# Working every second pair of weight slots in mirrored order (low matmuls first) in a float32 transformer kernel

### What does this kernel compute?

```python
for i in range(DEPTH):                       # DEPTH = 2
    sh1, sc1, g1, sh2, sc2, g2 = adaln(c, w_ada[i], b_ada[i])      # silu(c) @ w_ada + b
    hl = modulate(rmsnorm(xl), sh1, sc1)
    if i % 2 == 0:                           # layer 0: differential attention
        yl = (hl @ w_qkv -> q, k, v; rope; 8 heads x 2; keys also from the context) @ w_o
    else:                                    # layer 1: gated short convolution
        gb, gc, xv = split(hl @ w_in)
        yl = (gb * dwconv3(gc * xv, conv_w)) @ w_out
    xl = xl + g1 * yl
    u = dwconv3(modulate(rmsnorm(xl), sh2, sc2) @ w_up, conv_w)    # 2048 -> 2 x 5632
    g, v = split(u)
    xl = xl + g2 * ((silu(g) * v) @ w_down)                        # 5632 -> 2048
return rmsnorm(xl, final_gain)
```

### Which lines change?

Slots 0 and 1 are worked as before: high, high, low, low. Slots 2 and 3 are worked in mirrored order: low 2, low 3, high 2, high 3, all of it issued in the place of unit 3; in the place of unit 2 PE issues nothing. `w_used` of slots 2 and 3 is now added to by the last high matmul of the slot. The number of matmuls, their operands and the banks stay; `q`, the plain slabs and the first two slabs of `o` are as before. The diff:

```diff
@@ -1938,14 +1938,15 @@
                         ada_reduce(2)
 
 
-            def high(slot, bank, src, tile, n_tiles, is_first):
+            def high(slot, bank, src, tile, n_tiles, is_first, is_last=False):
 
                 for t in range(n_tiles):
                     for m in range(2):
-                        mm(ps[:, bank + m, :], w_hi[:, slot, t, P * m:P * m + P], src[:, tile + t, :],
-                           start=(is_first and t == 0), stop=False)
-
-            def low(slot, bank, src, tile, n_tiles, is_last):
+                        last = mm(ps[:, bank + m, :], w_hi[:, slot, t, P * m:P * m + P], src[:, tile + t, :],
+                                  start=(is_first and t == 0), stop=(is_last and t == n_tiles - 1))
+                return last
+
+            def low(slot, bank, src, tile, n_tiles, is_last=False):
 
                 for t in range(n_tiles):
                     for m in range(2):
@@ -1956,19 +1957,28 @@
             def k_unit(i, h, k):
 
                 n = 8 * i + (UNITS["k"] + 4 * h + k + 1)
-                pe.wait_ge(hi_made, n)
-                high(k, 4 * h, xs, 4 * k, 4, k == 0)
-                if k == 0:
-                    if first(i, h):
-                        pe.wait_ge(v_added, 24)
-                    else:
-                        pe.wait_ge(ctx_read, 2 * i + h)
-                high(k, 2, cs, 4 * k, 4, k == 0)
-                if k % 2 == 1:
+                if k == 3:
                     for d in (1, 0):
                         pe.wait_ge(lo_made, n - d)
-                        low(k - d, 4 * h, xs, 4 * (k - d), 4, k - d == 3)
-                        low(k - d, 2, cs, 4 * (k - d), 4, k - d == 3).then_inc(w_used, 1)
+                        low(k - d, 4 * h, xs, 4 * (k - d), 4)
+                        low(k - d, 2, cs, 4 * (k - d), 4)
+                    for d in (1, 0):
+                        high(k - d, 4 * h, xs, 4 * (k - d), 4, False, d == 0)
+                        high(k - d, 2, cs, 4 * (k - d), 4, False, d == 0).then_inc(w_used, 1)
+                if k < 2:
+                    pe.wait_ge(hi_made, n)
+                    high(k, 4 * h, xs, 4 * k, 4, k == 0)
+                    if k == 0:
+                        if first(i, h):
+                            pe.wait_ge(v_added, 24)
+                        else:
+                            pe.wait_ge(ctx_read, 2 * i + h)
+                    high(k, 2, cs, 4 * k, 4, k == 0)
+                if k == 1:
+                    for d in (1, 0):
+                        pe.wait_ge(lo_made, n - d)
+                        low(k - d, 4 * h, xs, 4 * (k - d), 4)
+                        low(k - d, 2, cs, 4 * (k - d), 4).then_inc(w_used, 1)
 
             def unit(quad, slot, bank, src, tile, n_tiles, is_first, is_last):
 
@@ -1981,14 +1991,19 @@
             def paired_unit(quad, slot, bank, src, tiles_of, k, n_units):
 
                 n = 4 * quad + (slot + 1)
-                tile, n_tiles = tiles_of(k)
-                pe.wait_ge(hi_made, n)
-                high(slot, bank, src, tile, n_tiles, k == 0)
-                if k % 2 == 1:
+                if slot == 3:
                     for d in (1, 0):
                         pe.wait_ge(lo_made, n - d)
-                        tile, n_tiles = tiles_of(k - d)
-                        low(slot - d, bank, src, tile, n_tiles, k - d == n_units - 1).then_inc(w_used, 1)
+                        low(slot - d, bank, src, *tiles_of(k - d))
+                    for d in (1, 0):
+                        high(slot - d, bank, src, *tiles_of(k - d), False, k - d == n_units - 1).then_inc(w_used, 1)
+                if slot < 2:
+                    pe.wait_ge(hi_made, n)
+                    high(slot, bank, src, *tiles_of(k), k == 0)
+                if slot == 1:
+                    for d in (1, 0):
+                        pe.wait_ge(lo_made, n - d)
+                        low(slot - d, bank, src, *tiles_of(k - d)).then_inc(w_used, 1)
 
             four_tiles = lambda k: (4 * k, 4)
```

### What does the profiler show before the change?

One profiled execution on the slowest core, in us unless ns is written; L12 is line 12 of the kernel. 1 busy time (PEld: TensorE's weight loads), 2 busy tenths in 40 slices (PEclk: granted clock), 3 DMA queues, 4 the chain that ended last, 5 costly groups with the idle time before them and its releaser, 6 DMA issues.

```text
span 2573.9 us, 39814 instructions
## 1 busy us (share of the span) xinstructions
PE 2513.7 (98%) x14330; PEld 2181.7 (85%) x14330; DVE 2045.4 (79%) x2724; ACT 1270.6 (49%) x1728; POOL 198.1 (8%) x301
## 2 busy tenths in 40 slices
PE   6999999998999999999999999999999999999998
PEld 4768888876898888888888988888988888888887
DVE  7988987776898889987788799889988877665443
ACT  5422233577565555555444544445655555554443
POOL 2102221000000001100111011101000000000000
PEclk9999999999999999999999999999999999999999
DMA  9877886433778778886899789968688766665553
GB/s 383 314 253 233 295 279 215 123 98 132 236 241 270 268 252 270 282 273 220 286 293 299 234 307 336 333 225 285 205 278 269 255 188 188 188 189 187 186 185 134
DMA packets 464926, 623.53 MB, mean 242 GB/s; under 512 B 18772, under 2 KB 404214, under 8 KB 457616
## 3 DMA queue, kind: packets, MB, share of 16 engines
q1 hardware_dynamic: 424256, 450.94, 52.9%
q0 software_dynamic: 40208, 170.51, 20.0%
q10 hardware_dynamic: 320, 0.13, 0.0%
HBM read 619.41 MB, written 2.10 MB: 241 GB/s over the span
## 4 chain that ended last, share of the span: by engine, by line
PE 76%; DVE 11%; DMA 4%; ACT 4%; issue 3%; SPq 0%; ACTq 0%; DVEq 0%; POOLq 0%
PE ps L1945 47%; PE ps L1952 24%; DMA raw<-in_sconv_w_in_dram 3%; DVE w_lo L1142 3%; DVE start_sum L1136 2%; DVE ada_sum L1216 1%; ACT w_hi L636 1%; PE ps L1862 1%; PE ps L1863 1%; PE ps L1864 1%; DVE v_rows L1190 1%; DVE ada_sum_b L1216 1%; DMA first_x<-in_w_ada_dram 1%; PE ps L2050 0%; DVE broad_sum L1278 0%
## 5 line engine op out<-in xcount | busy, mean ns | idle before, releaser
L636 ACT ACTIVATE w_hi<-raw 128x1024 fp32r<-128x1024 f32 (+1 forms) x800 | 821.5, 1039 | 926.5 <-PE ps L1952 722.4
L1142 DVE TENSOR_TENSOR w_lo<-raw,w_hi 128x1024 fp32r<-128x1024 f32 (+1 forms) x800 | 954.4, 1200 | 398.1 <-ACT w_hi L636 395.7
L1945 PE MATMUL ps<-xs,w_hi 128*128 128x512 f32 x3200 | 780.5, 394 | 0.3 <-DVE v_rows L1190 0.2
L1945 PEld LDWEIGHTS ps<-xs,w_hi 128*128 128x128 f32 x3200 | 587.4, 188 | 120.7 <-issue 6.6
L1952 PEld LDWEIGHTS ps<-xs,w_lo 128*128 128x128 f32 x3200 | 413.5, 191 | 17.1
L1952 PE MATMUL ps<-xs,w_lo 128*128 128x256 f32 x3200 | 420.1, 283 | 0.0
L1945 PE MATMUL ps<-act,w_hi 128*128 128x512 f32 x1408 | 340.5, 392 | 0.0
L1945 PEld LDWEIGHTS ps<-act,w_hi 128*128 128x128 f32 x1408 | 257.5, 188 | 49.2
L1952 PEld LDWEIGHTS ps<-act,w_lo 128*128 128x128 f32 x1408 | 181.6, 191 | 7.5
L1952 PE MATMUL ps<-act,w_lo 128*128 128x256 f32 x1408 | 183.9, 283 | 0.0
L1945 PE MATMUL ps<-xs_sin,w_hi 128*128 128x512 f32 x704 | 170.0, 392 | 1.1 <-ACT w_hi L636 0.9
(11 more groups left out here) (257 smaller groups left out, 2774.8 us busy)
## 6 DMA issues: line engine op xcount, KB each, us to landing
raw<-in_ffn_w_up_dram SPq DMA_DIRECT2D x352, 512.0 KB, 4.6
ada_ring<-in_w_ada_dram POOLq DMA_DIRECT2D x168, 512.0 KB, 5.2
raw<-in_ffn_w_down_dram SPq DMA_DIRECT2D x128, 512.0 KB, 4.4
raw<-in_attn_w_qkv_dram SPq DMA_DIRECT2D x96, 512.0 KB, 4.9
broad_ring<-in_w_ada_dram POOLq DMA_DIRECT2D x48, 1024.0 KB, 6.1
raw<-in_sconv_w_in_dram SPq DMA_DIRECT2D x96, 512.0 KB, 5.9
raw<-in_ffn_w_down_dram SPq DMA_DIRECT2D x64, 384.0 KB, 3.5
ada_ring_kv<-in_w_ada_dram POOLq DMA_DIRECT2D x40, 512.0 KB, 5.4
```

Of the source, the lines that this page charges most:

```text
L636: nc.scalar.activation(w_hi[:, slot, 0:n_tiles, :], raw[:, slot, 0:n_tiles, :], ACT.Copy).then_inc(hi_made, 1)
L1142: nc.vector.tensor_tensor(w_lo[:, slot, 0:n_tiles, :], raw[:, slot, 0:n_tiles, :], w_hi[:, slot, 0:n_tiles, :], ALU.subtract).then_inc(lo_ ...
L1945: mm(ps[:, bank + m, :], w_hi[:, slot, t, P * m:P * m + P], src[:, tile + t, :], start=(is_first and t == 0), stop=False)
```

### How long did it take before?

| what | value |
|---|---|
| median of 3 runs | 2577.11 us |
| profiled execution | 2575.56 us, its span 2573.9 us |
| mean granted TensorE clock | 0.995 |
| PE busy | 2513.7 us (98%) |
| PEld busy | 2181.7 us (85%) |
| DVE busy | 2045.4 us (79%) |
| ACT busy | 1270.6 us (49%) |
| DMA | mean 242 GB/s, 623.53 MB |

### What did the forecast say?

PE's own stream, busy 98% of the span, was taken as the bound. The terms -3.5 + 3.2 + 3.2 + 3.5 + 1.5 + 4 - 0.9 + 1.7 gave +12.7 us, so 2590 us, range 2583 to 2605.

### Did it help?

The kernel now needs 0.54% more time.

The changed kernel took 2590.72 us (median of 6 runs, 2589.37 to 2595.89) against 2577.32 for the one before (6 runs): ratio 1.0054, 95% interval 1.0041 to 1.0067. Forecast was 2590 us.

The account below looks back on a forecast made before the run.

Parts of the forecast that it names:

- The switches: 176 mirrored pairs, each merging switches between high and low matmuls: 0.02 us a pair, 3.5 us saved; ends 0 and 5.3.
- Rival B: At the 176 merged switches, each worth about 0.09 us instead of 0.02, so not slower; chance 0.09.
- The four certain stalls: Slab 2 of `up0`, `up1`, `sin`, `o`: PE waits for late low parts, costing 3.2, 3.2, 3.5 and 1.5 us, 11.4 together.
- The rest of `sin`: Slabs 3 to 19 of `sin`, short by 29.3 us together: 4 us taken, between 0 and 29.
- the wait of slab 19: PE's present wait for a high part in `sin` slab 19 is swallowed by the delay: -0.9 us.
- The clock: Lower granted clock after new PE waits in `up` and `sin`: one fall in three places, 1.7 us; ends 0 and 5.1.
- the third part: The granted clock falling behind new waits in `up0`, `up1` and `sin`: one fall counted, 1.7 us.
- the sign it gave itself: Two or three stretches at a lower granted clock, or none, would put the estimate of one fall wrong.
- My upper end of 5.1 us for three falls: Upper end of the cost of a lower granted clock behind the new waits in `up` and `sin`: 5.1 us.
- the wait in attention that was counted as one without a fall: A 2.14 us wait in attention, in the trace before, after which the granted clock stayed 1.00.

Follow-up runs that it names:

- filled waits: The change plus matmuls of no use in PE's two waits of slab 2 in `up0`, `sin`, `up1`; 2587.66 us, ratio 1.0046; second time 2590.12 us, 1.0045.
- the two profiles of the change: The changed kernel profiled in its first run, 2590.72 us (ratio 1.0054), and once more unaltered, 2591.61 us (1.0058).
- the first experiment: The change with mirrored order only where low parts were 3.66 us ahead, 152 of 176 pairs; 2573.34 us, ratio 0.9987 to the kernel before.
- slab 2 alone: The kernel before with mirrored order in three pairs only, slab 2 of `up0`, `sin` and `up1`; 2589.49 us, ratio 1.0048.
- low part 3 first: The change with DVE's low part 3 ahead of `add_shift` and what follows it, in slab 2 of `up0`, `sin`, `up1`; 2584.91 us, ratio 1.0031.

### Why was the prediction right, point by point?

- **The switches:** 3.5 us forecast at 0.02 us a pair, 3.2 us found in the profile, 0.020 a pair in `dn1` alone. The spacing that the Trainium skill gives for back-to-back matmuls (page "TensorE: Matmul & The Clock Gate", section "Wait — 56ns, not 53.3ns?"), by which a switch would be free, does not hold for these: the number of switches alone moved `dn1` by 1.19 us. Rival B falls too, since a switch is worth 0.02 us and not 0.09. In `k` no gain shows: a slab takes 22.84 us before and 22.87 in the change.
- **The four certain stalls:** (`up0`, `up1`, `sin`, `o`) forecast 3.2, 3.2, 3.5, 1.5; with the clock out of the way (filled waits) 3.1, 3.3, 3.3 to 3.5 and 1.6. The mechanism, DVE's list between low parts 2 and 3, is shown by moving it. In `sin` the stall was not as certain as it was called: in the two profiles of the change it was 3.7 and 5.2 us.
- **The rest of `sin`:** the term was +4 with the wait of slab 19 at -0.9, so 3.1 less 0.4 for its switches; found +0.6 and +0.4 us in the two profiles of the change, +1.5 and +4.4 with the waits filled. The reason for a small value (producers paced by the loads, a shortage paid once) held; too much was taken because the falls of the clock in slabs 2 and 3, which I had put in another term, gave the producers more of a lead. The -0.9 belonged to another cause, as the first experiment shows. That slab 3 would be covered by the delay of slab 2 is shown by taking it away.
- **The clock:** the third part was wrong, by the sign it gave itself (two or three stretches, or none). One fall at 1.7 us was taken; the two profiles of the change had three and two, worth 2.9 + 2.8 + 1.6 = 7.3 us in the first (each step less what the waits alone cost in that profile) and 0 + 2.6 + 1.6 = 4.2 in the second. My upper end of 5.1 us for three falls was too low: a stretch at the lower clock can last 6.8 us, where the earlier trace rows had shown 3.4. And the wait in attention that was counted as one without a fall is no such case: the same code had a fall there in six of the eleven profiles.
- **Not seen:** `up0` slab 21 lost 0.4 to 1.0 us in seven of the nine profiles that mirrored it. In the change ACT waited there once for a weight load, 3.6 us, which in the trace of before it did not. Why that load comes later in the mirrored order I did not settle; nothing was tried on it.
- The sum came out right, 2590 against 2590.7, and that it came this near was luck, since errors met: 2.1 to 2.3 us too much for the rest of `sin` stand against 2.5 to 5.6 too little for the clock, up to 1.7 too little for the stall in `sin` and 0.9 for `up0` slab 21. Both profiles of the change are of the slowest run of their set, so the missing terms may be smaller in the median run.

### What carries over to other kernels?

Before a reordering that asks for an operand earlier, lay the producer's end against the new time of need for every use, not for the mean: of 176 places three cost nearly everything, and leaving 24 (those, `o` slabs 2 and 3, slab 3 of `up` and the stretch of `sin` with a tight lead) in the old order turned 0.54% slower into 0.13% faster. A shortage that repeated over 17 slabs, whose producers were paced by their loads, was paid here about once, by its largest (2.3 to 4.2 us, however it is measured), and not by its sum of 29. And a new stall on the matmul engine has to be priced with the lower clock behind it, which in the two profiles of the change added 0.4 to 0.7 of what the waits of the three slabs cost themselves.

### What did the runs show of the hardware that was not expected?

- Behind the same two waits of 1.7 and 1.2 us in `up0` slab 2, the clock fell to 1.2 GHz in one profile of the change and not in the other, nor in "slab 2 alone": 6.8 us at the lower clock or none, behind the same waits. A single wait of 2.85 us (`up0`) was followed by 6.8 us of it. With 1.7 to 1.9 us of waiting in one piece ("low part 3 first") there was no fall at the three places.
- Matmuls whose result nobody reads kept the clock up in all six places where they filled the waits, but the time they saved could not be told by the medians.
- Eight 512 column matmuls right behind 256 column ones take 1.84 us instead of 1.82, and it is the first five that are slower (in `dn1` of the kernel before 233, 236, 228, 232 and 231 ns from start to start, then 227; medians); a run of 32 keeps 227 ns each to its end. The first low matmul behind highs is short, 113 ns, and the second 119, where the later ones take 120. Together that is 25 - 8 = 17 ns for a switch each way, within the 15 to 20 that `dn1` showed, so the other direction, which the prediction took to be without effect, gives a little back.
